# First head's first eight experts from the eight best of each side, and the second head's first tile routed second

### What does this kernel compute?

```python
def peer_ffn(h, w_q, sub_keys, u_table, v_table):
    ...
    q = (xt @ w_q).reshape(n, PEER_HEADS, 2, PEER_HALF)          # 8 heads, 2 sides, 128
    s = jnp.einsum('nhpc,pkc->nhpk', q, sub_keys).astype(jnp.float32)
    sv, si = lax.top_k(s, PEER_TOPK)                             # 16 of 128 on each side
    cand = (sv[:, :, 0, :, None] + sv[:, :, 1, None, :]).reshape(n, PEER_HEADS, PEER_TOPK * PEER_TOPK)
    cand_idx = (si[:, :, 0, :, None] * N_KEYS + si[:, :, 1, None, :]).reshape(n, PEER_HEADS, PEER_TOPK * PEER_TOPK)
    top_s, pos = lax.top_k(cand, PEER_TOPK)                      # 16 of 256
    experts = jnp.take_along_axis(cand_idx, pos, axis=-1)
    gates = jax.nn.softmax(top_s, axis=-1)
    ...
        u = u_table[eblk]
        act = jax.nn.gelu(jnp.einsum('nd,nhkd->nhk', xblk, u).astype(jnp.float32), approximate=False) * gblk
        v = v_table[eblk]
        return jnp.einsum('nhk,nhkd->nd', act.astype(v.dtype), v)
```

### What was edited?

The first pass (`route_halves`) takes its first eight experts from the 64 sums of the eight best of each side. For any of the eight largest of the 256 sums, both terms are among the eight best of their side, so they are the same experts. The second half of the side searches, the 256 sums and the replacement come after these eight are stored. The pass of head 1, tile 0 becomes the second one (after unit 1), that of head 0, tile 1 the third (after unit 2) and that of head 1, tile 1 the fourth (after unit 3); unit 0 has none behind it. `routed(h, t)` gives the new count at which each pass is done, and the waits, the exponentials, gates and score copies follow this order.

```diff
--- before.py
+++ after.py
@@ -40,6 +40,7 @@
 ALPHA = 2.0 ** 0.25
 LEVELS = 6
 RU = 6
+ROUTED = {(1, 0): 2, (0, 1): 3}
 
 
 C_ID, C_IOTA, NKEPT = 0, 128, 144
@@ -1369,9 +1370,14 @@
     return k.nc.vector.scalar_tensor_tensor(out=x, in0=x, scalar=ALPHA, in1=ps, op0=ALU.mult, op1=ALU.add)
 
 
+def routed(h, t):
+
+    return ROUTED.get((h, t), 2 * h + t + 1)
+
+
 def exps(k, act, h, t):
 
-    act.wait_ge(k.s_shift, 2 * h + t + 1)
+    act.wait_ge(k.s_shift, routed(h, t))
     k.nc.scalar.activation(k.gates[:, t, h, :], k.gates[:, t, h, :], ACT.Exp).then_inc(k.s_exp, 1)
 
 
@@ -1392,21 +1398,21 @@
     v.drain()
 
 
-def experts(k, h, t, j):
+def experts(k, h, t, j, side=TOPK):
 
     v, d, n = k.nc.vector, k.nc.vector.drain, j.stop - j.start
-    pf, hot, ef, ex = k.pf[:, :, j], k.hot[:, :, j, :], k.ef[:, :, j], k.ex[:, j]
-    v.tensor_scalar(k.pij[:, 0, j], k.ti[:, j], 4, None, ALU.logical_shift_right)
-    v.tensor_scalar(k.pij[:, 1, j], k.ti[:, j], 15, None, ALU.bitwise_and)
+    pf, hot, ef, ex = k.pf[:, :, j], k.hot[:, :, j, 0:side], k.ef[:, :, j], k.ex[:, j]
+    v.tensor_scalar(k.pij[:, 0, j], k.ti[:, j], side.bit_length() - 1, None, ALU.logical_shift_right)
+    v.tensor_scalar(k.pij[:, 1, j], k.ti[:, j], side - 1, None, ALU.bitwise_and)
     d()
     v.tensor_copy(pf, k.pij[:, :, j])
     d()
     for i in range(2):
-        v.tensor_tensor(hot[:, i], pf[:, i].rearrange("p (n a) -> p n a", a=1).to_broadcast((P, n, TOPK)),
-                        k.kept[:, C_IOTA:C_IOTA + TOPK].rearrange("p (a n) -> p a n", a=1).to_broadcast((P, n, TOPK)), ALU.is_equal)
+        v.tensor_tensor(hot[:, i], pf[:, i].rearrange("p (n a) -> p n a", a=1).to_broadcast((P, n, side)),
+                        k.kept[:, C_IOTA:C_IOTA + side].rearrange("p (a n) -> p a n", a=1).to_broadcast((P, n, side)), ALU.is_equal)
     d()
     for i in range(2):
-        v.tensor_tensor(hot[:, i], hot[:, i], k.sif[:, i, :].rearrange("p (a n) -> p a n", a=1).to_broadcast((P, n, TOPK)), ALU.mult)
+        v.tensor_tensor(hot[:, i], hot[:, i], k.sif[:, i, 0:side].rearrange("p (a n) -> p a n", a=1).to_broadcast((P, n, side)), ALU.mult)
     d()
     for i in range(2):
         v.tensor_reduce(ef[:, i], hot[:, i], AX.X, ALU.add)
@@ -1416,7 +1422,56 @@
     return v.tensor_copy(k.idx[:, t, h, j], ex)
 
 
-def route(k, dve, h, t, halves=False):
+def pairs(k, out, n):
+
+    return k.nc.vector.tensor_tensor(out.rearrange("p (a b) -> p a b", b=n),
+                                     k.sv[:, 0, 0:n].rearrange("p (a b) -> p a b", b=1).to_broadcast((P, n, n)),
+                                     k.sv[:, 1, 0:n].rearrange("p (a b) -> p a b", a=1).to_broadcast((P, n, n)), ALU.add)
+
+
+def route_halves(k, dve, h, t):
+
+    v, d = k.nc.vector, k.nc.vector.drain
+    sv, si, sif, tv, ti = k.sv, k.si, k.sif, k.tv, k.ti
+    best, rest, n = slice(0, 8), slice(8, 16), 8
+    flat = k.cand[:].rearrange("p a b -> p (a b)")
+    block = flat[:, 0:n * n]
+    dve.wait_ge(k.s_s, 2 * h + t + 1)
+    for i in range(2):
+        v.max(sv[:, i, best], k.sc[:, t, i, :])
+    d()
+    pairs(k, block, n)
+    for i in range(2):
+        v.max_index(si[:, i, best], sv[:, i, best], k.sc[:, t, i, :])
+    d()
+    v.max(tv[:, best], block)
+    v.tensor_copy(sif[:, :, best], si[:, :, best])
+    d()
+    v.max_index(ti[:, best], tv[:, best], block)
+    d()
+    experts(k, h, t, best, n).then_inc(k.s_ahead, 1)
+    for i in range(2):
+        v.match_replace(k.sc2[:, i, :], sv[:, i, best], k.sc[:, t, i, :], -3.0e38)
+    d()
+    for i in range(2):
+        v.max(sv[:, i, rest], k.sc2[:, i, :])
+    d()
+    pairs(k, flat, TOPK)
+    for i in range(2):
+        v.max_index(si[:, i, rest], sv[:, i, rest], k.sc2[:, i, :])
+    d()
+    v.tensor_copy(sif[:, :, rest], si[:, :, rest]).then_inc(k.s_scored, 1)
+    v.match_replace(k.cand2[:], tv[:, best], flat, -3.0e38)
+    d()
+    v.max(tv[:, rest], k.cand2[:])
+    d()
+    v.max_index(ti[:, rest], tv[:, rest], k.cand2[:])
+    v.tensor_tensor(k.gates[:, t, h, :], tv[:], tv[:, 0:1].to_broadcast((P, TOPK)), ALU.subtract).then_inc(k.s_shift, 1)
+    d()
+    experts(k, h, t, rest).then_inc(k.s_idx, 1)
+
+
+def route(k, dve, h, t):
 
     v, d = k.nc.vector, k.nc.vector.drain
     sv, si, sif, cand, tv, ti, pij, pf, hot, ef, ex = k.sv, k.si, k.sif, k.cand, k.tv, k.ti, k.pij, k.pf, k.hot, k.ef, k.ex
@@ -1426,21 +1481,7 @@
     v.tensor_tensor(cand[:], sv[:, 0, :].rearrange("p (a b) -> p a b", b=1).to_broadcast((P, TOPK, TOPK)),
                     sv[:, 1, :].rearrange("p (a b) -> p a b", a=1).to_broadcast((P, TOPK, TOPK)), ALU.add)
     d()
-    flat, best, rest = cand[:].rearrange("p a b -> p (a b)"), slice(0, 8), slice(8, 16)
-    if halves:
-        v.max(tv[:, best], flat)
-        d()
-        v.max_index(ti[:, best], tv[:, best], flat)
-        v.match_replace(k.cand2[:], tv[:, best], flat, -3.0e38)
-        d()
-        experts(k, h, t, best).then_inc(k.s_ahead, 1)
-        v.max(tv[:, rest], k.cand2[:])
-        d()
-        v.max_index(ti[:, rest], tv[:, rest], k.cand2[:])
-        v.tensor_tensor(k.gates[:, t, h, :], tv[:], tv[:, 0:1].to_broadcast((P, TOPK)), ALU.subtract).then_inc(k.s_shift, 1)
-        d()
-        experts(k, h, t, rest).then_inc(k.s_idx, 1)
-        return
+    flat = cand[:].rearrange("p a b -> p (a b)")
     best16(v, lambda _: tv[:], lambda _: ti[:], lambda _: flat, lambda _: k.cand2[:], range(1))
     v.tensor_scalar(pij[:, 0], ti[:], 4, None, ALU.logical_shift_right)
     v.tensor_scalar(pij[:, 1], ti[:], 15, None, ALU.bitwise_and)
@@ -1689,7 +1730,7 @@
             for g in range(4 * NB - 2, QUARTERS):
                 rest(g)
             first_tile()
-            route(k, dve, 0, 0, halves=True)
+            route_halves(k, dve, 0, 0)
 
         return {"sync": sync, "tensor": tensor, "scalar": scalar, "vector": vector}
 
@@ -1796,7 +1837,7 @@
                         if n == TOPK // 2:
                             pool.wait_ge(s_idx, 1)
                         if j == 0:
-                            pool.wait_ge(s_idx, 2 * h + t + 1)
+                            pool.wait_ge(s_idx, routed(h, t))
                         pool.wait_ge(s_dot, n - RU + 1)
                         up(n)
                     for m in due(u)[len(due(u)) * i // UNIT:len(due(u)) * (i + 1) // UNIT]:
@@ -1912,7 +1953,9 @@
                 if u in WIDE_MM:
                     widen(WIDE_MM.index(u))
                 h, r = divmod(u - PER_HEAD - 1, PER_HEAD)
-                if r == 0 and 2 <= h + AHEAD < HEADS:
+                if u == 2:
+                    score(2)
+                if r == 0 and 3 <= h + AHEAD < HEADS:
                     score(h + AHEAD)
 
         def scalar(act):
@@ -1926,7 +1969,7 @@
 
                 act.wait_ge(s_smm, h + 1)
                 if h:
-                    act.wait_ge(s_scored, 2 * (h - 1) + t + 1)
+                    act.wait_ge(s_scored, routed(h - 1, t))
                 for i in range(2):
                     ins = nc.scalar.copy(k.sc[:, t, i, :], pk[i][:, t * P:(t + 1) * P])
                 ins.then_inc(s_s, 1)
@@ -1964,21 +2007,21 @@
             scores(0, 1)
             for u in range(UNITS):
                 g, r = divmod(u, PER_HEAD)
-                if u == 1:
-                    exps(k, act, 0, 1)
-                if r > 1 and g + 1 < HEADS:
+                if r == 2 and g + 2 < HEADS:
+                    query(g + 2)
+                if r > 1 and g + 1 < HEADS and u != 3:
                     exps(k, act, g + 1, r - 2)
                 if 1 <= u <= CLOSER:
                     diagonal(u - 1)
-                if r == 2 and g + 2 < HEADS:
-                    query(g + 2)
                 act.wait_ge(s_dot, UNIT * u + UNIT)
                 x = dots[:, UNIT * u:UNIT * (u + 1)]
                 nc.scalar.activation(x, x, ACT.Gelu).then_inc(s_gelu, 1)
                 if u == 0:
                     query(1)
                     scores(1, 0)
+                if u == 2:
                     scores(1, 1)
+                    exps(k, act, 0, 1)
                 if u >= CLOSER:
                     diagonal(u)
                 if u in WIDE_COPY:
@@ -1991,13 +2034,15 @@
                 if r == 3 and g + 2 < HEADS:
                     scores(g + 2, 0)
                     scores(g + 2, 1)
+                if u == 3:
+                    exps(k, act, 1, 1)
             root(1)
 
         def vector(dve):
             v, d = nc.vector, nc.vector.drain
             def gate(h, t):
 
-                dve.wait_ge(s_exp, 2 * h + t + 1)
+                dve.wait_ge(s_exp, routed(h, t))
                 v.tensor_reduce(gsum[:], k.gates[:, t, h, :], AX.X, ALU.add)
                 d()
                 v.reciprocal(grec[:], gsum[:])
@@ -2012,7 +2057,7 @@
             def weigh(u):
                 t, h, j = place(UNIT * u)
                 dve.wait_ge(s_gelu, u + 1)
-                dve.wait_ge(s_gate, 2 * h + t + 1)
+                dve.wait_ge(s_gate, routed(h, t))
```

(9 more changed lines are left out.)

### What does the profiler show before the change?

How to read it: one execution, slowest core, us unless ns; L and a number is a source line. 1 busy time by engine, 2 the same in 40 slices (tenths; PEclk the granted TensorE clock), 3 DMA queues, 4 the chain that set the end, 5 groups by cost and what they waited for, 6 DMA issues and landing times.

```text
span 2414.1 us, 37754 instructions
## 1 busy us (share of the span) xinstructions
PE 2150.4 (89%) x15287; PEld 1508.2 (62%) x15287; DVE 1529.0 (63%) x2602; ACT 684.0 (28%) x1366; POOL 669.2 (28%) x539
## 2 busy tenths in 40 slices
PE   7999999999999999998988998978887787777776
PEld 7999999999899999987644444433332332222222
DVE  7778888888765555548776577667445444444445
ACT  6555555455344444432211111111011000000000
POOL 1000000000000000004654554655455445444442
PEclk9999999999999999999999999999999999999999
DMA  6433333333367666677999999999999999999997
GB/s 206 137 97 102 104 88 98 102 89 100 106 184 193 186 188 185 194 261 301 414 423 425 423 427 426 427 427 427 427 427 426 426 427 427 427 427 427 427 427 297
DMA packets 346273, 708.19 MB, mean 293 GB/s; under 512 B 13835, under 2 KB 270435, under 8 KB 279779
## 3 DMA queue, kind: packets, MB, share of 16 engines
q0 software_dynamic: 74176, 537.01, 52.8%
q1 hardware_dynamic: 271684, 168.55, 23.9%
q10 hardware_dynamic: 240, 0.22, 0.0%
HBM read 703.63 MB, written 2.10 MB: 292 GB/s over the span
## 4 chain that ended last, share of the span: by engine, by line
DMA 33%; PE 16%; DVE 4%; issue 2%; POOL 2%; DVEq 1%; ACT 0%; POOLq 0%; ACTq 0%
DMA down_rows<-in_v_table,experts 17%; DMA rows<-in_v_table,experts 8%; PE bank L1899 7%; DMA rows<-in_u_table,experts 5%; PE project L1899 3%; DMA up_rows<-in_u_table,experts 3%; PE bank L232 2%; PE bank L1815 1%; DVE rows L2009 1%; PE project L232 1%; POOL down_rows L1780 1%; POOL rows L1780 0%; PE bank L1842 0%; PE bank L1857 0%; POOL rows L1774 0%
## 5 line engine op out<-in xcount | busy, mean ns | idle before, releaser
L2009 DVE CUSTOM_DVE_ANT_0 rows<-rows,h 128x2048 f32<-128x2048 f32 x170 | 389.0, 2291 | 338.7 <-DMA rows<-in_u_table,experts 338.7
L1899 PE MATMUL bank<-down_rows,diagonal 128*128 128x512 f32 x908 | 423.2, 602 | 86.4 <-DMA down_rows<-in_v_table,experts 67.3
L1774 POOL DMA_INDIRECT rows<-in_u_table,experts x170 | 188.4, 1108 | 1122.6 <-DVE experts L1416 1045.5
L1899 PEld LDWEIGHTS bank<-down_rows,diagonal 128*128 128x128 f32 x908 | 167.1, 190 | 329.9 <-issue 182.8
L217 DVE TENSOR_TENSOR w_half_rest<-w_half,w_half_high 128x1024 fp32r<-128x1024 f32 x224 | 271.3, 1219 | 160.5 <-ACT w_half_high L196 160.3
L232 PE MATMUL project<-hT_high,w_half_high 128*128 128x272 f32 (+1 forms) x1152 | 351.1, 305 | 0.4 <-PEq L239 0.3
L1899 PE MATMUL bank<-rows,diagonal 128*128 128x512 f32 x612 | 286.9, 606 | 54.9 <-DMA rows<-in_v_table,experts 41.5
L232 PE MATMUL project<-hT,w_half_high 128*128 128x272 f32 (+1 forms) x1152 | 329.3, 286 | 0.0
L232 PE MATMUL project<-hT_high,w_half_rest 128*128 128x272 f32 (+1 forms) x1152 | 328.8, 285 | 0.0
L2009 DVE CUSTOM_DVE_ANT_0 up_rows<-up_rows,h 128x2048 f32<-128x2048 f32 x86 | 196.9, 2291 | 177.0 <-DMA up_rows<-in_u_table,experts 177.0
L1780 POOL DMA_INDIRECT down_rows<-in_v_table,experts x153 | 221.3, 1446 | 297.9 <-PE bank L1899 289.5
(11 more groups left out here) (413 smaller groups left out, 3516.8 us busy)
## 6 DMA issues: line engine op xcount, KB each, us to landing
w_half<-in_w_in SPq DMA_DIRECT2D x176, 512.0 KB, 4.2
w_half<-in_w_branch_a SPq DMA_DIRECT2D x32, 512.0 KB, 4.0
out_w<-in_w_out SPq DMA_DIRECT2D x16, 1024.0 KB, 5.5
query_w<-in_w_q_peer SPq DMA_DIRECT2D x10, 1024.0 KB, 21.3
w_half<-in_w_branch_b SPq DMA_DIRECT2D x16, 512.0 KB, 4.0
out_w<-in_w_q_peer SPq DMA_DIRECT2D x6, 1024.0 KB, 25.3
lora_weights<-in_w_in SPq DMA_DIRECT2D x4, 896.0 KB, 14.0
rows<-in_u_table,experts POOLq DMA_INDIRECT x170, 21.1
```

What stands on the lines that cost most here:

```text
L1774: pool.indirect_dma_start(ur[n % RU], None, w["u_table"][0], bass.IndirectOffsetOnAxis(ap=k.idx[:, t, h, j:j + 1], axis=0)).then_inc(s_u[n ...
L1899: mm = nc.tensor.matmul(acc[t][c][:], dg[n % RD][:], vr[n % RV][:, quarter(c)], start=(n == 0), stop=(n == last(t, c)), skip_group_check=True)
L2009: v.tensor_tensor_reduce(ur[n % RU], ur[n % RU], k.h[:, n // (HEADS * TOPK), :], 1.0, 0.0, ALU.mult, ALU.add, dots[:, n:n + 1]).then_inc(s ...
```

### What were the times without the change?

| | |
|---|---|
| median of 3 runs | 2417.31 us (2414.12 to 2417.95) |
| the profiled execution | 2416.0 us, its span 2414.1 us |
| PE busy | 2150.4 us (89%) |
| DVE (VectorE) busy | 1529.0 us (63%) |
| ACT (ScalarE) busy | 684.0 us (28%) |
| POOL (GpSimd) busy | 669.2 us (28%) |
| DMA | 708.19 MB, mean 293 GB/s; the gather queue's packets took 52.8% of the time of 16 engines |

### What happened to the run time?

The edit hardly moved the run time (+0.19%).

The changed kernel takes 2420.62 us (median of 21 runs, 2418.26 to 2423.11), the kernel before 2415.69 us beside it (21 runs, 2413.43 to 2417.95). The ratio is 1.0019, with a 95% interval of 1.0013 to 1.0025: the change makes it 4.9 us slower.

A forecast was written before the change was run, and what follows sets the result against it. Row gathers at about 427 GB/s were taken to bound the kernel. VectorE's chain to the first indices, 4.2 us against 7.8, starts them 3.6 us earlier: 2417.3 less 3.6 is 2413.7 us, range 2409.5 to 2417.5.

The forecast's parts named there:

- the new order keeps the queue fed: Gathers after the start: four more dot products free buffers first, so the queue stays fed; no gain counted beyond 3.6 us.
- The slow case I named: Gather queue: waits on scores stop VectorE, the queue runs dry once for about 8 us, 2422 us; slower given 0.06.
- three routing passes in a row: VectorE, after the second, third and fourth unit: passes of about 10 us each, part of the slower case at 2422 us.
- The gathers start earlier into idle transfer engines: Start of the gathers: VectorE's chain to the first indices takes 4.2 us against 7.8 us, so they start 3.6 us earlier.
- the lookup of the eight experts: VectorE's first pass: one-hot tiles of half the size cut it from 2.7 us to about 2.0 us.
- The first search with the small sum: VectorE's chain before the second side search: loses two MATCH_REPLACE8, gains a sum of 64; 1.8 us becomes about 1.5 us.
- the search of the 64 sums: VectorE's first pass: replaces second side search, 256 sums, their search and replacement; 3.4 us shrinks to about 0.7 us.
- the queue would drain sooner: Gather queue: filled 3.6 us earlier, it would also drain 3.6 us sooner, with eleven rows in flight.

### Why was the prediction wrong?

I forecast 2413.7 us (range 2409.5 to 2417.5), 0.15% faster, and the kernel became 0.19% slower (2420.62 us against 2415.69). The forecast took off 3.6 us from 2417.3 us, the median of three runs; over 21 runs the kernel before took 2415.69 us, so its level was also 1.6 us too high.

**The main cause.** In the changed kernel ScalarE copies the scores of head 2 before it takes the exponential of head 1, tile 1, and TensorE computes these scores only after unit 2 (the third group of four slots), at 1201.82 us, where it was after unit 1, at 1188.29 us. VectorE's gate for that tile, the sum and scaling of these exponentials, waits 11.62 us, the dot products behind it free no row buffers, GpSimd issues nothing for 18.04 us, and the transfers fall to 190, 312 and 392 GB/s in three windows of 10 us, which loses 8.8 us against the kernel before. With the exponential alone taken ahead of the copies, the kernel took 2412.44 us (ratio 0.9985), and with the score products alone put back after unit 1, 2413.23 us (0.9985). Two different edits that loosen the same hold remove the same loss, so this is shown and not only argued.

**The step that failed.** I said that the new order keeps the queue fed because four more dot products come ahead of the next routing pass, and that the passes are as many as before. It did not stay fed: no gather was issued for 18.04 us, and 8.8 us of transfers were lost. I followed VectorE and the queue through the new order, and took ScalarE's part as ready whenever VectorE asks. But the diff also moves copies and exponentials on ScalarE and score products on TensorE, and a gate on VectorE needs such an exponential. That a wait had to come could be estimated from the trace of the kernel before. TensorE was busy for 79.90 of the 80 us from 1150 to 1230, and four slots with their query products took it 18.5 us there. The score products began 95.3 us behind the first MAX8 (1188.29 less 1093.03), so a unit later they come at about 114 us, my estimate; VectorE reached that gate at 91.7 us (1184.73). Measured were 110.5 us in the changed kernel, and 91.3 us with the products after unit 1 and all else as changed. The Trainium skill, "Perfetto Trace Analysis", section "Sequencer Loop", describes each engine's sequencer as reading one instruction after another, each waiting for its semaphores. The trace agrees: the exponential's input was there at 1190.5 us and it ran at 1204.99 us, behind a copy that waited 19.29 us for something it does not need.

**The slow case I named.** I had put it as: waits on scores in the new order stop VectorE, the queue runs dry once for about 8 us, 2422 us. I gave it a chance of 0.06, and it is close to what happened: late scores stop VectorE by way of the exponential behind their copies, 8.8 us of transfers are lost, and the time is 2420.62 us. The 8 us were not worked out from any row, so that the number came so near is luck: I named the wait without looking for the instruction that would have to wait. My other reason for it, three routing passes in a row, plays no part: they are also in the two kernels that took 2412.44 and 2413.23 us, whose rate stays at 423 GB/s and more from 1200 to 1240 us.

**What was right, and its size.** The gathers start earlier into idle transfer engines: the first issue comes 4.96 us behind the first MAX8 and not 8.09, a gain of 3.1 us where I had summed 3.6. The missing 0.5 us is the lookup of the eight experts: I had it at 2.0 us for tiles of half the size, and it took 2.5 us (1093.45 to 1095.98 us), hardly less than the 2.7 us before. The first search with the small sum took 1.4 us (forecast 1.5) and the search of the 64 sums 0.75 us (forecast 0.7). Where nothing holds the queue, this start reaches the end: with the new order and the exponential ahead of the copies, the kernel took 2415.93 us (ratio 0.9998) with the first pass of the kernel before and 2412.44 us (0.9985) with the new one. That is 3.5 us by the medians and 3.1 by the ratios, whose intervals (0.9989 to 1.0007, 0.9976 to 0.9994) overlap a little, so the size is known to a microsecond or two.

**What was right in words, and weak in reasoning.** I said that the queue would drain sooner and that the new order answers this. The first part is true, and the second once ScalarE's hold is gone (2412.44 us): with the new first pass alone in the old order the kernel took 2415.43 us (0.9997), as the routing passes after the first four and the next four dot products still held the issues back by 11.35 and 9.33 us and the rate fell to 376 and 326 GB/s, which gave 2.9 of the 3.1 us back. Of the orders tried, the early start is worth something only in the new one, and there only without the hold.

**The longest waits did not rank the causes.** Another wait of 9.76 us ahead of a gate, from a query copy moved ahead of an exponential, looked as bad. With that copy put back the wait was gone, the wait at the next gate grew from 11.62 to 25.27 us, and the kernel still took 2418.95 us (1.0013); the 1.7 us between that and the changed kernel are not told from zero. With only the exponential moved ahead of the score copies, such a wait was still there (10.63 us) and the kernel took 2412.44 us. During the 9.76 us GpSimd issued four more gathers, and the transfers went on at 413 and 419 GB/s; around the 11.62 us it issued none for 18.04 us, and they fell to 190 GB/s.

### What carries over to other kernels?

When a diff changes the order of work, follow every engine whose order it touches, not only the busy ones: for each instruction moved, write down what it waits for and what stands behind it. A short operation that another engine needs soon belongs ahead of one that waits for a far result. Where a bounded set of buffers feeds a saturated queue, look whether the next release comes earlier too: here an earlier start was nearly all given back where it did not.

### What did the runs show of the hardware?

GpSimd's issue of one gather mostly took 0.93 to 0.94 us (1.28 at most) while VectorE was in routing work or idle, and nearly always 1.9 to 2.9 us where VectorE ran dot products, which read two operands of 128x2048, all through it (up to 1260 us in the kernel before, the changed one and the one with the new first pass alone). From the last of these three:

```profile
1121.50 1.91 POOL L1815 DMA_INDIRECT rows<-in_u_table,experts  x1 [0.30 <-issue]
...
1125.93 0.93 POOL L1815 DMA_INDIRECT up_rows<-in_u_table,experts  x1 [0.30 <-issue]
```

The first stands beside dot products, the second beside the routing pass. The Trainium skill, "GPSIMD Engine Reference", section "Key points", says that GpSimd shares its interfaces to SBUF with VectorE and contends with instructions that read two inputs there; these durations agree with it, and no run here isolates it. A gather of 1.05 MB takes 2.46 us at 427 GB/s, so that an issue of 2.82 us with the 0.30 us behind it is slower than the transfer it starts; one of 1.91 us, the commoner length there, is not. The long ones may be a part of the slow recovery after the dip, 312 and 392 GB/s while VectorE ran dot products almost without a pause; so may TensorE's granted clock, 0.80 in the first of these windows. Neither was tested.
